# Attention: the shift of two of the four score rows moves from TensorE to VectorE, and one small table is loaded earlier

## The chip, the cores and the metric

The kernel runs on one core of one Trainium2 chip. A core has five engines that run side by side: TensorE (PE in the profile, with its weight loads as PEld), VectorE (DVE), ScalarE (ACT), GpSimd (POOL) and SyncE (SP, here only a queue that issues DMAs). They wait for each other on semaphores. TensorE writes its results into PSUM, eight banks of 512 float32 columns for each of 128 partitions. The metric is the device time of one execution in microseconds.

## The reference, cut to what matters

The model is two layers of four mixers side by side (mLSTM, differential attention, Mamba-2, HGRN2). The change touches the attention and the small gate stage ahead of the recurrences. What the attention computes:

```python
def diff_attend(q, k, v, lam):                      # 4 heads x 2 maps, 32 channels each
    s = jnp.einsum('bqhmd,bkhmd->bhmqk', q, k).astype(F32) * (DA_QK ** -0.5)
    p = jax.nn.softmax(s, axis=-1)
    w = p[:, :, 0] - lam * p[:, :, 1]
    return jnp.einsum('bhqk,bkhv->bqhv', w, v)
# 2048 latent queries see 2048 + 256 keys; in layer 0 the 256 context queries see the 256 context keys
```

In the gate stage of layer 0 the modulation vectors of layer 1, `silu(c) @ w_mod + b_mod`, are computed beside the gates.

## The kernel before, in words

All matrices are float32. The stages follow each other with barriers between them: modulation, projection, then for each layer gates, states, mixing, attention, output.

**Attention.** Queries are taken in groups of four tiles of 128 (four groups, and in layer 0 a fifth of two context tiles). Each group has two halves x (two heads each), so a half has four score rows r = 0 to 3 (two heads by two maps), whose 32 channels lie on four row groups of the TensorE array. A half is swept over 18 key tiles, one *step* i for each; a layer has 144 steps (148 in layer 0). Each step has two *half-steps* p, for rows 2p and 2p+1. The softmax needs the maximum of each query's scores, and the kernel computes the scores twice: a first pass (`maximum`, line L2448 through `scored`) writes scores with queries on the partitions, and VectorE reduces them (L2312); the second pass (`scores`, L2496) writes them transposed, keys on the partitions. The negated maxima are cut into three bf16 pieces (POOL, L2243 to L2246), turned by TensorE (L2474) and copied (L2381). They are then added to the second-pass scores inside PSUM by a small bf16 matmul with three rows (`shifted`, L2502). ScalarE applies exp (L2399), TensorE multiplies with V (`values`, L2514), and POOL adds the exponentials of a half over its key tiles (L2266), from which TensorE later makes the sums of the softmax.

**Order and queues.** Every engine's order is written out. TensorE's half-step is: the two second-pass scores, one first-pass job for a later half (two matmuls, on the other two row groups, into banks 6 and 7), the two shifts, then the two V products of the step before. Each matmul in float32 has two passes in the trace. First-pass jobs fill the half-steps of all but the last 21 to 23 steps of a layer. `Turns` keeps a semaphore for "full" and one for "free" of each PSUM bank, and hands the pairs (0, 1) and (2, 3) out in turn to the second-pass scores, to the turned maxima and to the extras (sums, turned sums, two turned accumulators, in four consecutive steps of each half). A job that takes one pair shifts the turn, so that the scores behind it get the pair of the half-step just before. Bank 6 and bank 7 have only one use, one buffer each for the first pass. The exponentials lie in a ring of four buffers (`PTB`), freed by V product and POOL.

**Gate stage.** SyncE issues the small inputs, then for layer 0 the bias row (L927), six weight blocks of 2 MB for layer 1's modulation (L930) and last the constant `pair` (L931). TensorE waits for both the bias row and `pair` (L1139) ahead of the first two of these products, and behind those stand the transposes of the scanned maxima M (L1145), from which the rest of the stage follows.

Of the kernel before, what the change touches and what calls it, by code (L numbers as in the profile page):

```python
# [22 lines left out]
ALU = mybir.AluOpType  # L23
# [3 lines left out]
P = 128  # L27
# [836 lines left out]
def gates(k, l):  # L864

    nc = k.nc
    with ExitStack() as c:
# [46 lines left out]
        with nc.Block() as block:  # L914
            @block.sync
            def _(sp):
# [1169 lines left out]
def attention(k, l):  # L2086
# [57 lines left out]
    with ExitStack() as c:  # L2144
# [11 lines left out]
        MT = two("MT", [P, QG * P], BF16)  # L2156
        AS = two("AS", [P, 2, QG * P])
        rd = k.sb(c, "rd", [P, QG, RG])
        om = two("om", [P, QG, DH])
# [14 lines left out]
                      "dve_step act_step pool_step lam_dot lam_exp ready mneg_ready mm_ready pv_done added acc_free sq_ready "  # L2174
                      "ssq_ready rstd_ready out_ready z_in0 z_in1 stored0 stored1")
        bk = Turns(k, c, uses)

        with nc.Block() as block:
# [31 lines left out]
            def _(gp):  # L2210
# [38 lines left out]
                for i in SLOTS:  # L2249
                    for x in due.get(i, []):  # L2250
                        pieces(x)
                    if 0 <= i < len(steps) and steps[i][1]:
                        x, n = steps[i]
                        w = groups[halves[x][0]][1] * P
                        for pr in range(2):
                            rs = slice(2 * pr, 2 * pr + 2)
                            for r in (2 * pr, 2 * pr + 1):
                                if n == 1:
                                    bk.freed(gp, ("st", i - 1, r))
                                bk.freed(gp, ("st", i, r))  # L2260
# [14 lines left out]
            def _(dve):  # L2275
# [12 lines left out]
                def maxima(x):  # L2288
                    nq, n = groups[halves[x][0]][1], len(groups[halves[x][0]][3])
                    if x:  # L2290
                        for j in range(2):
                            bk.freed(dve, (end[x], j))
                        dve.wait_ge(s["mm_ready"], x)
# [13 lines left out]
                def maximum(job):  # L2307
                    x, q, nn, a, pr = job[1:]
                    lo, hi = groups[halves[x][0]][3][a]
                    for j in range(2):  # L2310
# [55 lines left out]
            def _(act):  # L2366
# [11 lines left out]
                def turned(x):  # L2378
                    w = groups[halves[x][0]][1] * P
                    bk.wait(act, ("turn", x))  # L2380
                    bk.release(A(MT[x % 2][:, 0:w], bk["turn", x][:].bitcast(BF16)[:, 0:w], ACT.Copy), ("turn", x))  # L2381

                def accumulated(x, j):
                    w = groups[halves[x][0]][1] * P
# [5 lines left out]
                for i in SLOTS:  # L2390
                    for p in range(2):
                        if 0 <= i < len(steps):
                            w = groups[halves[steps[i][0]][0]][1] * P
                            if i >= PTB:
                                act.wait_ge(s["pv_done"], 2 * (i - PTB) + 1 + p)
                                act.wait_ge(s["added"], added[i - PTB] - 1 + p)
                            for r in (2 * p, 2 * p + 1):
                                bk.wait(act, ("st", i, r))
                                bk.release(A(PT[i % PTB][:, r, 0:w], bk["st", i, r][:, 0:w], ACT.Exp, scale=scale), ("st", i, r))  # L2399
                        if p == 0 and i in turn:  # L2400
                            turned(turn[i])
                        if i - 1 in last:
                            accumulated(steps[i - 1][0], p)
# [24 lines left out]
            def _(pe):  # L2428
# [48 lines left out]
                def maximum(job):  # L2477
                    x, q, nn, a, pr = job[1:]
                    lo, hi = groups[halves[x][0]][3][a]
                    for j in range(2):  # L2480
                        bk.take(pe, (job, j))
                        for i in range(nn):
                            ins = scored(bk[job, j], x, q + i, a, 2 * pr + j, i * (hi - lo))
                        bk.done(ins, (job, j))

                def scores(i, p):
# [6 lines left out]
                    for r in (2 * p, 2 * p + 1):  # L2493
                        bk.take(pe, ("st", i, r))
                        o_ = bk["st", i, r][:, 0:nq * P]
                        T(o_, QK[rows(r), 2 + a0, kt * P:(kt + 1) * P], QK[rows(r), a0, t0 * P:(t0 + nq) * P], start=True, stop=False)  # L2496

                def shifted(i, p):
                    x, n = steps[i]
                    nq = groups[halves[x][0]][1]  # L2500
                    for r in (2 * p, 2 * p + 1):
                        bk.done(T(bk["st", i, r][:, 0:nq * P], oneb[DQ * r:DQ * r + 3, :], MT[x % 2][DQ * r:DQ * r + 3, 0:nq * P],  # L2502
                                  start=False, stop=True), ("st", i, r))

                def values(i, j):
# [5 lines left out]
                    for m in range(2):  # L2511
                        r = 2 * j + m
                        bk.freed(pe, ("st", i, r))
                        ins = T(k.bank[4 + j][64 * m:64 * m + 64, 0:w], va[:, kts[n], 2 * halves[x][1] + j], PT[i % PTB][:, r, 0:w],  # L2514
# [28 lines left out]
                for i in SLOTS:  # L2543
                    for p in range(2):
                        if 0 <= i < len(steps):
                            scores(i, p)
                        if mx[i][p]:
                            maximum(mx[i][p])
                        if 0 <= i < len(steps):
                            shifted(i, p)  # L2550
                        if p == 0 and i in turn:
                            turned(turn[i])
                        if 0 < i <= len(steps):
                            values(i - 1, p)
                    for job in extras[i]:
                        {"sm": sums, "sr": turned_sums, "ot": heads}[job[0]](job)
# [204 lines left out]
```

## Time and profile before

| | us |
|---|---|
| median of three runs (lowest, highest) | 5933.59 (5918.35, 5942.54) |
| profiled execution: its own time | 5931.59 |
| profiled execution: span | 5929.7 |
| PE busy | 5450.2 (92%) |
| DVE busy | 2914.2 (49%) |
| POOL busy | 2308.2 (39%) |
| ACT busy | 1675.7 (28%) |
| the first-pass reductions L2312 | 654.5 (1016 instructions) |
| POOL sums L2266 | 1265.8 (548 instructions) |

The shares are means over stages with different limits. In the timeline rows below, the first column is the start in us, the second how long the group took, then engine, line, operation, output<-input, shapes, the count, and in brackets the idle time of the engine before it with what ended it. A matmul's end is modelled, so starts are compared, not ends.

### The profile page before, as it was taken

How to read it: one execution, taken by the hardware profiler on the slowest of the kernel's cores; microseconds unless marked ns; L12 is line 12 of the kernel's file. 1: busy time of each engine (PE TensorE's matmuls, PEld its weight loads, DVE VectorE, ACT ScalarE, POOL GpSimd, SP SyncE). 2: the span in 40 equal slices, each digit the busy share in tenths (PEclk: the TensorE clock that was granted, in tenths of full speed). 3: DMA queues.
4: the chain of work that ended last, by engine and by line, in shares of the span. 5: the costliest groups of instructions: out<-in, count | busy, mean ns of one | idle time of the engine just before them, and what ended most of it. 6: DMA issues, size and time to landing. Idle time of an engine off the chain costs nothing. (4 is left out here: it accounts for less than half of the span.)

```text
span 5929.7 us, 74508 instructions
## 1 busy us (share of the span) xinstructions
PE 5450.2 (92%) x26120; PEld 2867.8 (48%) x26120; DVE 2914.2 (49%) x4926; ACT 1675.7 (28%) x4031; POOL 2308.2 (39%) x1695
## 2 busy tenths in 40 slices
PE   5999999967888799998999999999688879999989
PEld 2445454436777433332445544544467763333334
DVE  1444545434777655551113455455557766555212
ACT  1111111111444244444002212212123333444411
POOL 0112211113444279998001111111234435999910
PEclk7999999986999899999999999999779988999989
DMA  6232322247222100000623333332462220000032
GB/s 237 88 103 97 103 99 99 96 159 225 83 95 97 64 1 8 8 6 7 245 104 109 103 99 103 99 101 93 140 192 92 85 79 24 5 4 8 5 126 87
DMA packets 380770, 530.62 MB, mean 89 GB/s; under 512 B 109073, under 2 KB 266569, under 8 KB 374065
## 3 DMA queue, kind: packets, MB, share of 16 engines
q1 hardware_dynamic: 354690, 453.12, 23.1%
q10 hardware_dynamic: 19728, 40.41, 1.8%
q0 software_dynamic: 6048, 33.11, 1.5%
q8 instruction: 182, 2.98, 0.2%
q14 instruction: 122, 0.99, 0.1%
HBM read 372.13 MB, written 154.08 MB: 89 GB/s over the span
## 5 line engine op out<-in xcount | busy, mean ns | idle before, releaser
L607 PE MATMUL psum<-group_W,projection_hT 128*128 128x512 f32 (+4 forms) x5016 | 1954.9, 547 | 5.9 <-DVE projection_hT L729 5.7
L607 PEld LDWEIGHTS psum<-group_W,projection_hT 128*128 128x128 f32 x5016 | 951.2, 191 | 973.5 <-issue 932.0
L2266 POOL TENSOR_TENSOR attention_PS<-attention_PS 128x1024 f32<-128x1024 f32 x548 | 1265.8, 2351 | 83.6 <-ACT attention_PS L2399 75.9
L2312 DVE TENSOR_REDUCE attention_mxp<-psum 128x1 f32<-128x512 f32 (+1 forms) x1016 | 654.5, 686 | 543.4 <-PE psum L2448 543.4
L459 POOL TENSOR_TENSOR projection_cx<-projection_cx,projection_cw 128x768 f32<-128x768 f32 x102 | 186.8, 1831 | 1688.5 <-DMA projection_cw<-in_ss_conv_w 1688.5
L2399 ACT ACTIVATE attention_PS<-psum 128x512 f32<-128x512 f32 (+1 forms) x1168 | 630.6, 592 | 719.4 <-PE psum L2502 701.5
L2448 PE MATMUL psum<-attention_QK 32*128 32x512 f32 (+1 forms) x2592 | 772.6, 612 | 9.1 <-DVE attention_mxp L2301 6.1
L2496 PE MATMUL psum<-attention_QK 32*128 32x512 f32 x2336 | 665.6, 643 | 0.0
L2514 PE MATMUL psum<-attention_PS,attention_va 128*64 128x512 f32 x2336 | 628.9, 617 | 0.0
L680 ACT ACTIVATE projection_ut<-psum 128x256 f32<-128x256 f32 (+2 forms) x322 | 127.3, 406 | 1417.9 <-PE psum L607 1406.7
L2632 PE MATMUL psum<-output_W,output_yT 128*128 128x512 f32 x1088 | 478.5, 599 | 21.1 <-DMA output_W<-in_w_out 21.1
L782 DVE TENSOR_SCALAR projection_e<-projection_e 128x256 f32<-128x256 f32 (+1 forms) x170 | 59.0, 347 | 848.5 <-ACT projection_e L692 848.5
L2496 PEld LDWEIGHTS psum<-attention_QK 32*128 32x128 f32 x2336 | 181.7, 185 | 445.6 <-issue 401.0
L2448 PEld LDWEIGHTS psum<-attention_QK 32*128 32x128 f32 x2592 | 304.8, 189 | 75.4 <-DVE attention_mxp L2301 42.2
L2632 PEld LDWEIGHTS psum<-output_W,output_yT 128*128 128x128 f32 x1088 | 206.6, 192 | 269.1 <-issue 247.2
L1593 POOL TENSOR_TENSOR mixing_Xk<-mixing_E,mixing_hkT 128x256 f32<-128x256 f32 x238 | 192.0, 807 | 312.9 <-ACT mixing_E L1660 305.5
L786 DVE RECIPROCAL projection_e<-projection_e 128x256 f32<-128x256 f32 (+1 forms) x136 | 292.8, 2153 | 4.7
L607 PE MATMUL psum<-projection_W,projection_hT 128*128 128x512 f32 (+3 forms) x712 | 294.4, 537 | 0.0
L2514 PEld LDWEIGHTS psum<-attention_PS,attention_va 128*64 128x64 f32 x2336 | 116.1, 135 | 354.2 <-issue 325.6
L1937 PE MATMUL psum<-mixing_mats,mixing_hg 128*128 128x128 f32 x1904 | 280.9, 292 | 0.0
L1660 ACT ACTIVATE mixing_E<-psum 128x512 f32<-128x512 f32 x238 | 141.5, 595 | 413.9 <-PE psum L1937 411.4
L1937 PEld LDWEIGHTS psum<-mixing_mats,mixing_hg 128*128 128x128 f32 x1904 | 235.4, 195 | 28.9 <-issue 0.9
(361 smaller groups left out, 6151.5 us busy)
## 6 DMA issues: line engine op xcount, KB each, us to landing
u<-projection_ut SPq DMA_DIRECT2D x240, 256.0 KB, 2.0
projection_cx<-xbc SPq DMA_DIRECT2D x306, 128.0 KB, 2.2
projection_cw<-in_ss_conv_w SPq DMA_DIRECT2D x102, 384.0 KB, 4.4
mixing_hg<-u SPq DMA_DIRECT2D x34, 1024.0 KB, 5.1
group_W<-in_w_in SPq DMA_DIRECT2D x8, 2316.0 KB, 18.8
output_y<-y SPq DMA_DIRECT2D x34, 512.0 KB, 4.5
group_W<-in_w_in POOLq DMA_DIRECT2D x6, 2316.0 KB, 28.7
xbc<-projection_ut SPq DMA_DIRECT2D x34, 384.0 KB, 2.4
```

Source lines behind the costliest of these rows:

```text
L459: st.then(TT(cx[:, 0:3], cx[:, 0:3], cw[:], ALU.mult))
L607: ins = nc.tensor.matmul(ps[n % RING][:, lo - c0:lo - c0 + w], hT[b][:, q], W[q][:, lo:lo + w], start=(q == 0), stop=(q == KT - 1))
L786: st.then(nc.vector.reciprocal(eb, eb))
L1593: G.tensor_tensor(skew(Xk[v % 2][:], 0, [[w, 2], [2 * w, P // w], [1, w]]), skew(E[v % 2][:], 0, [[256 + w, 2], [2 * w, P // w], [1, w]]), ...
L1937: ins = T(bk[job][:, i * P:(i + 1) * P], hcol(t, "hg_f", i * P, P), m, start=True, stop=True)
L2266: G.tensor_tensor(SA[x % 2][:, rs, 0:w], one[:, rs, 0:w], PT[i % PTB][:, rs, 0:w], ALU.add) \
L2312: bk.release(V.tensor_reduce(mxp[x % 2][:, q:q + nn, 2 * pr + j, a], bk[job, j][:, 0:nn * (hi - lo)].rearrange("p (q n) -> p q n", q=nn), ...
L2399: bk.release(A(PT[i % PTB][:, r, 0:w], bk["st", i, r][:, 0:w], ACT.Exp, scale=scale), ("st", i, r))
L2448: return T(out[:, at:at + hi - lo], QK[rows(r), a0, t * P:(t + 1) * P], QK[rows(r), 2 + a0, lo:hi], start=True, stop=True)
L2496: T(o_, QK[rows(r), 2 + a0, kt * P:(kt + 1) * P], QK[rows(r), a0, t0 * P:(t0 + nq) * P], start=True, stop=False)
L2514: ins = T(k.bank[4 + j][64 * m:64 * m + 64, 0:w], va[:, kts[n], 2 * halves[x][1] + j], PT[i % PTB][:, r, 0:w], start=(n == 0), stop=(n == ...
L2632: ins = nc.tensor.matmul(bk["o", n, a][:], yT[n % 2][:, q], W[:, q, a * 512:(a + 1) * 512], start=(q == 0), stop=(q == KT - 1))
```

## The change

Three edits. First, for rows 2 and 3 the small shift matmul is gone: at the end of the half before, TensorE spreads the negated maxima of these rows over all partitions (new `spread`, 2 matmuls a half), ScalarE copies them to a new table MB, and in each step VectorE adds MB to the scores from PSUM and writes the exponentials' buffer (new `lifted`, two adds a step); ScalarE then applies exp in place, from SBUF. Second, a first-pass job is one use of bank 6 that covers banks 6 and 7, and VectorE reduces both with one instruction. Third, `pair` is loaded ahead of the bias row and the weights.

```diff
                 if more:
+                    sp.dma_start(pair[:], k.x["c_pair"]).then_inc(s["bias_in"], 16)
                     sp.dma_start(brow[:], k.x["b_mod"][l + 1].unsqueeze(0)).then_inc(s["bias_in"], 16)
...
-                    sp.dma_start(pair[:], k.x["c_pair"]).then_inc(s["bias_in"], 16)
...
             if mx[i][p]:
-                uses += [((mx[i][p], j), 6 + j) for j in range(2)]
+                uses.append((mx[i][p], 6))
...
+            if p == 1 and i in turn:
+                u = next(pair)
+                uses += [(("mb", turn[i], j), u + j) for j in range(2)]
...
                 def maximum(job):                       # VectorE
                     x, q, nn, a, pr = job[1:]
                     lo, hi = groups[halves[x][0]][3][a]
+                    bk.wait(dve, job)
+                    bk.release(V.tensor_reduce(mxp[x % 2][:, q:q + nn, 2 * pr:2 * pr + 2, a].rearrange("p q r -> p r q"),
+                                               both(6, nn * (hi - lo)).rearrange("p j (q n) -> p j q n", q=nn),
+                                               AX.X, ALU.max), job)
+
+                def lifted(i):
...
+                    if steps[i][1] == 0:
+                        dve.wait_ge(s["mb_ready"], 2 * x + 2)
+                    if i >= PTB:
+                        dve.wait_ge(s["pv_done"], 2 * (i - PTB) + 2)
+                        dve.wait_ge(s["added"], added[i - PTB])
                     for j in range(2):
-                        bk.wait(dve, (job, j))
-                        bk.release(V.tensor_reduce(mxp[x % 2][:, q:q + nn, 2 * pr + j, a],
-                                                   bk[job, j][:, 0:nn * (hi - lo)].rearrange("p (q n) -> p q n", q=nn),
-                                                   AX.X, ALU.max), (job, j))
+                        bk.wait(dve, ("st", i, 2 + j))
+                        bk.release(V.tensor_tensor(PT[i % PTB][:, 2 + j, 0:w], bk["st", i, 2 + j][:, 0:w], MB[x % 2][:, j, 0:w],
+                                                   ALU.add), ("st", i, 2 + j))
...
                     for job in mx[i]:                   # VectorE, slot i
                         if job:
                             maximum(job)
+                    if 0 <= i < len(steps):
+                        lifted(i)
                     for x in due.get(i, []):
                         maxima(x)
...
+                            if p:                       # ScalarE
+                                for r in (2, 3):
+                                    bk.freed(act, ("st", i, r))
+                                    A(PT[i % PTB][:, r, 0:w], PT[i % PTB][:, r, 0:w], ACT.Exp, scale=scale) \
+                                        .then_inc(s["low_exp"], 1)
...
                 def maximum(job):                       # TensorE
                     x, q, nn, a, pr = job[1:]
                     lo, hi = groups[halves[x][0]][3][a]
+                    bk.take(pe, job)
                     for j in range(2):
-                        bk.take(pe, (job, j))
                         for i in range(nn):
-                            ins = scored(bk[job, j], x, q + i, a, 2 * pr + j, i * (hi - lo))
-                        bk.done(ins, (job, j))
+                            ins = scored(k.bank[6 + j], x, q + i, a, 2 * pr + j, i * (hi - lo))
+                    bk.done(ins, job)
...
-                        if 0 <= i < len(steps):
-                            shifted(i, p)
+                        if 0 <= i < len(steps) and p == 0:
+                            shifted(i)
```

TensorE, two half-steps in the middle of the first half of layer 0, before (L2496 second-pass scores, L2448 first pass, L2502 shifts, L2514 V products):

```order
L2496 MATMUL psum<-attention_QK 128x512 x2
L2448 MATMUL psum<-attention_QK 128x512 x2
L2502 MATMUL psum<-attention_MT,attention_oneb 128x512 x2
L2514 MATMUL psum<-attention_PS,attention_va 64x512 x2
L2496 MATMUL psum<-attention_QK 128x512 x2
L2448 MATMUL psum<-attention_QK 128x512 x2
L2502 MATMUL psum<-attention_MT,attention_oneb 128x512 x2
L2514 MATMUL psum<-attention_PS,attention_va 64x512 x2
```

The same place now (L2538 scores, L2490 first pass, L2556 shifts, L2571 V products):

```order
L2538 MATMUL psum<-attention_QK 128x512 x2
L2490 MATMUL psum<-attention_QK 128x512 x2
L2556 MATMUL psum<-attention_MT,attention_oneb 128x512 x2
L2571 MATMUL psum<-attention_PS,attention_va 64x512 x2
L2538 MATMUL psum<-attention_QK 128x512 x2
L2490 MATMUL psum<-attention_QK 128x512 x2
L2571 MATMUL psum<-attention_PS,attention_va 64x512 x2
```

Only the shifts of every second half-step are gone; nothing else of TensorE's order moved there.

VectorE in a half with extras, before (L2312 first-pass reductions, L2323 and L2324 the softmax sums, L2338 and L2341 the heads; four L2312 are one step):

```order
L2312 TENSOR_REDUCE attention_mxp<-psum 128x1 x32
L2323 RECIPROCAL psum<-psum 128x16
L2324 TENSOR_TENSOR attention_rd<-psum,attention_lmp 128x16
L2312 TENSOR_REDUCE attention_mxp<-psum 128x1 x4
L2338 TENSOR_TENSOR attention_om<-psum,attention_rd 128x256
```

VectorE now, around the end of a half's first-pass jobs (L2318 the merged reductions, L2333 the adds, L2301 the negated maxima):

```order
L2318 TENSOR_REDUCE attention_mxp<-psum 128x2x2 x2
L2333 TENSOR_TENSOR attention_PS<-psum,attention_MB 128x512 x2
L2301 TENSOR_REDUCE attention_mneg<-attention_mxp 128x16
L2318 TENSOR_REDUCE attention_mxp<-psum 128x2 x2
L2333 TENSOR_TENSOR attention_PS<-psum,attention_MB 128x512 x2
```

A step was four reductions; it is two, each of twice the size, and then two adds, ahead of whatever else VectorE does in that step.

SyncE in the gate stage of layer 0:

```order
 L925 DMA gates_pick<-in_c_pick 128x256
-L927 DMA gates_brow<-in_b_mod 1x3072
-L930 DMA gates_wm<-in_w_mod 128x8x512 x6
-L931 DMA gates_pair<-in_c_pair 128x2
+L927 DMA gates_pair<-in_c_pair 128x2
+L928 DMA gates_brow<-in_b_mod 1x3072
+L931 DMA gates_wm<-in_w_mod 128x8x512 x6
```

The 1 KB table went from behind 12 MB of weights to ahead of them.

## Rows read from the trace of the kernel before

**Rows 1.** Stretches in us, busy us (count) of PE, PEld, DVE, ACT, POOL; PE clock; DMA.

```profile
2098.00:2744.00 646.00, 644.16 (x3946) 228.53 (x3946) 337.92 (x580) 310.77 (x575) 611.80 (x291) 1.00 0.02 5
1500.00:1900.00 400.00, 353.11 (x3181) 293.88 (x3180) 297.70 (x613) 161.02 (x533) 169.48 (x208) 1.00 0.28 93
```

**Rows 2.** Timeline of one step in mid-half, PE, PEld and DVE.

```profile
2402.74 0.70 PE L2496 MATMUL psum<-attention_QK 32*128 32x512 f32 x2
2403.93 1.29 DVE L2312 TENSOR_REDUCE attention_mxp<-psum 128x1 f32<-128x512 f32 x2 [1.02 <-PE psum L2448]
2405.28 0.18 PEld L2448 LDWEIGHTS psum<-attention_QK 32*128 32x128 f32 x1
2407.34 0.70 PE L2496 MATMUL psum<-attention_QK 32*128 32x512 f32 x2
```

**Rows 3.** Half-steps without a first-pass job; POOL's sums; TensorE's waits for POOL's pieces.

```profile
2736.73 0.70 PE L2496 MATMUL psum<-attention_QK 32*128 32x512 f32 x2
2741.30 0.70 PE L2496 MATMUL psum<-attention_QK 32*128 32x512 f32 x2
...
2443.43 6.97 POOL L2266 TENSOR_TENSOR attention_PS<-attention_PS 128x1024 f32<-128x1024 f32 x3
...
  POOL attention_MM L2246: 11.5, 8
```

**Rows 4.** Timeline of the gate stage of layer 0, and landing of its weights.

```profile
1254.18 21.25 SPq L930 DMA_DIRECT2D gates_wm<-in_w_mod  x6
DMA to landing us min/median/max: 8.5/19.1/19.8
1276.47 0.23 DVE L992 CAST gates_idb<-all_ident 128x128 bf16<-128x128 f32 x1
1290.10 1.91 PE L1121 MATMUL psum<-gates_brow,gates_orow 1*32 1x512 f32 x2 [22.34 <-DMA gates_pair<-in_c_pair]
1297.92 1.31 PE L1145 MATMUL psum<-all_ident,gates_M 36*128 36x36 f32 x18
```

**Rows 5.** Timeline of a half-step in which no bank is waited for.

```profile
2454.67 0.70 PE L2448 MATMUL psum<-attention_QK 32*128 32x512 f32 x2
2455.85 0.69 DVE L2312 TENSOR_REDUCE attention_mxp<-psum 128x1 f32<-128x512 f32 x1 [2.00 <-PE psum L2448]
2456.12 1.09 ACT L2399 ACTIVATE attention_PS<-psum 128x512 f32<-128x512 f32 x2 [0.72 <-PE psum L2502]
```

**Rows 6.** Timeline of the attention's prologue: reductions over two banks.

```profile
2050.83 1.22 DVE L2301 TENSOR_REDUCE attention_mxp<-psum 128x2 f32<-128x1024 f32 x1
2051.96 1.22 DVE L2301 TENSOR_REDUCE attention_mxp<-psum 128x2 f32<-128x1024 f32 x1
2052.10 0.19 PEld L2448 LDWEIGHTS psum<-attention_QK 32*128 32x128 f32 x2 [0.83 <-DVE attention_mxp L2301]
```

**Rows 7.** Lines of DVE: count, ns minimum/median/maximum, starts, forms.

```profile
L1814 DVE TENSOR_TENSOR mixing_sP<-psum,mixing_Pm x68: 668/684/694, 1450.3 to 4842.8; 128x512 f32<-128x512 f32 x68
L1762 DVE TENSOR_TENSOR mixing_Xq<-mixing_E,mixing_hqT x238: 407/419/2032, 1439.5 to 4857.6; 128x256 f32<-128x256 f32 x119
```

**Rows 8.** Timeline: around steps with extras, around a turn, the sum of squares.

```profile
2449.07 0.70 PE L2496 MATMUL psum<-attention_QK 32*128 32x512 f32 x2
2470.42 0.70 PE L2496 MATMUL psum<-attention_QK 32*128 32x512 f32 x2
...
2430.36 0.70 PE L2496 MATMUL psum<-attention_QK 32*128 32x512 f32 x2
2432.98 0.71 PE L2496 MATMUL psum<-attention_QK 32*128 32x512 f32 x2
...
2479.91 1.21 DVE L2362 TENSOR_REDUCE attention_ssq<-attention_sq 128x16 f32<-128x1024 f32 x1
```

**Rows 9.** Timeline of the first, slow half-steps of layer 0's attention.

```profile
2073.84 1.22 PE L2448 MATMUL psum<-attention_QK 32*128 32x512 f32 x1 [0.75 <-DVE attention_mxp L2312]
2075.95 0.69 DVE L2312 TENSOR_REDUCE attention_mxp<-psum 128x1 f32<-128x512 f32 x1 [1.57 <-PE psum L2448]
```

More of the change, by code:

```diff
@@ L2157, in attention @@
         AS = two("AS", [P, 2, QG * P])
+        MB = two("MB", [P, 2, QG * P])
         rd = k.sb(c, "rd", [P, QG, RG])
@@ L2174, in attention @@
                       "dve_step act_step pool_step lam_dot lam_exp ready mneg_ready mm_ready pv_done added acc_free sq_ready "
-                      "ssq_ready rstd_ready out_ready z_in0 z_in1 stored0 stored1")
+                      "ssq_ready rstd_ready lifted low_exp mb_ready out_ready z_in0 z_in1 stored0 stored1")
         bk = Turns(k, c, uses)
+        both = lambda bank, w: k.psum[:, 512 * bank:512 * bank + 1024].rearrange("p (j n) -> p j n", j=2)[:, :, 0:w]
         with nc.Block() as block:
@@ L2256, in _ @@
                             rs = slice(2 * pr, 2 * pr + 2)
[L2257 to L2260, printed above, removed]
+                            if pr:
+                                gp.wait_ge(s["low_exp"], 2 * i + 2)
+                            else:
+                                for r in range(2):
+                                    if n == 1:
+                                        bk.freed(gp, ("st", i - 1, r))
+                                    bk.freed(gp, ("st", i, r))
                             if n == 1 and x >= 2:
@@ L2290, in maxima @@
                     if x:
-                        for j in range(2):
-                            bk.freed(dve, (end[x], j))
+                        bk.freed(dve, end[x])
                         dve.wait_ge(s["mm_ready"], x)
@@ L2381, in turned, with spread @@
                     bk.release(A(MT[x % 2][:, 0:w], bk["turn", x][:].bitcast(BF16)[:, 0:w], ACT.Copy), ("turn", x))
+                def spread(x):
+                    w = groups[halves[x][0]][1] * P
+                    if x >= 2:
+                        for j in range(2):
+                            bk.freed(act, ("st", last[x - 2], 2 + j))
+                    for j in range(2):
+                        bk.wait(act, ("mb", x, j))
+                        bk.release(A(MB[x % 2][:, j, 0:w], bk["mb", x, j][:, 0:w], ACT.Copy), ("mb", x, j))
+                    for j in range(2):
+                        bk.freed(act, ("mb", x, j))
+                        act.sem_inc(s["mb_ready"], 1)
                 def accumulated(x, j):
@@ L2393, in _ @@
                             w = groups[halves[steps[i][0]][0]][1] * P
[L2394 to L2397, printed above, removed]
+                            if p:
[3 more added lines that the diff above has]
+                                        .then_inc(s["low_exp"], 1)
+                            elif i >= PTB:
+                                act.wait_ge(s["pv_done"], 2 * (i - PTB) + 1)
+                                act.wait_ge(s["added"], added[i - PTB] - 1)
+                            for r in range(2) if p == 0 else ():
                                 bk.wait(act, ("st", i, r))
@@ L2401, in _ @@
                             turned(turn[i])
+                        if p == 1 and i in turn:
+                            spread(turn[i])
                         if i - 1 in last:
@@ L2495, in scores, with spread, shifted @@
                         o_ = bk["st", i, r][:, 0:nq * P]
-                        T(o_, QK[rows(r), 2 + a0, kt * P:(kt + 1) * P], QK[rows(r), a0, t0 * P:(t0 + nq) * P], start=True, stop=False)
-                def shifted(i, p):
+                        ins = T(o_, QK[rows(r), 2 + a0, kt * P:(kt + 1) * P], QK[rows(r), a0, t0 * P:(t0 + nq) * P],
+                                start=True, stop=(p == 1))
+                        if p:
+                            bk.done(ins, ("st", i, r))
+                def spread(x):
+                    bk.freed(pe, ("turn", x))
+                    w = groups[halves[x][0]][1] * P
+                    for j in range(2):
+                        r = 2 + j
+                        bk.take(pe, ("mb", x, j))
+                        bk.done(T(bk["mb", x, j][:, 0:w], oneb[DQ * r:DQ * r + 3, :], MT[x % 2][DQ * r:DQ * r + 3, 0:w],
+                                  start=True, stop=True), ("mb", x, j))
+                def shifted(i):
                     x, n = steps[i]
                     nq = groups[halves[x][0]][1]
-                    for r in (2 * p, 2 * p + 1):
+                    for r in range(2):
                         bk.done(T(bk["st", i, r][:, 0:nq * P], oneb[DQ * r:DQ * r + 3, :], MT[x % 2][DQ * r:DQ * r + 3, 0:nq * P],
@@ L2554, in _ @@
                             values(i - 1, p)
+                        if p == 1 and i in turn:
+                            spread(turn[i])
                     for job in extras[i]:
```

7 lines of the change are left out of this document (6 added, 1 removed).

## The prediction, as put on record before the changed kernel was run

> **What bounds the kernel now.** I first read the page's busy shares, then a table by stretches, since the shares are means over stages. In the attention of layer 0 TensorE is busy 644 of 646 us at full clock and POOL 612 of 646 [rows 1]. Both are candidates, and a busy PE is not yet a bound, since its ends are modelled. The timeline of one step decides. The scores of a half-step start at 2402.74. VectorE begins its two reductions at 2403.93, 1.19 later, and ends them 1.29 later at 2405.22; the first-pass weights for bank 7 of the next half-step are loaded at 2405.28, 0.25 behind the scores there (2407.34 less a half-step of 2.30 is 2405.03); the next scores follow 2.06 after that, at 2407.34 [rows 2]. From 2402.74 to 2407.34 are two half-steps and 4.60 us, and the chain 1.19 + 1.29 + 0.06 + 2.06 = 4.60 closes it. So the step is set by a loop of TensorE and VectorE over the single buffers in banks 6 and 7. TensorE's own work is almost as long: without first-pass jobs, where no bank is waited for, a step takes 2741.30 - 2736.73 = 4.57, so 2.29 a half-step [rows 3]. POOL's sums are 2.31 apart (6.97 for three, less 2.35 for the last, over two), two in each of 17 of 18 steps: 4.36 a step [rows 3], the floor below both.
>
> In the gate stage of layer 0 TensorE stands 22.34 us until `pair` lands [rows 4].
>
> **The change part by part.**
>
> *TensorE.* 292 steps lose one pair of shifts. A half-step held by the first pass is 2.06 from that first pass to the next scores, shifts or not [rows 2]; without shifts this is all there is, 2.06 instead of 2.29, so TensorE's step is 4.35. The spreading (36 matmuls in all) hides behind the holds of the turn steps below.
>
> *The loop over banks 6 and 7.* Both banks are now taken together and freed together. First-pass start to reduction start is 2455.85 - 2454.67 = 1.18 where both banks are written at once [rows 5]. A reduction over two banks takes 1.22, and the matmul that waited started 0.05 behind its end (2050.83 + 1.22 = 2052.05, then 2052.10) [rows 6]. So one first pass follows the other by at least 1.18 + 1.22 + 0.05 = 2.45, in both half-steps: 4.90 a step. TensorE comes to its first pass after 2.06 and waits 0.39 each time. What the removed shifts give back lies inside this wait. Against 4.59, the mean of the steps now, a plain step is 0.31 longer.
>
> *VectorE.* It takes a second two-bank reduction 1.13 behind the first [rows 6]. For the add from PSUM with one SBUF operand the nearest row is one of the same shape, 0.68 [rows 7]; start to start I take 0.61, as for two reductions of 512 (1.29 less 0.68 [rows 2]). Count from the first pass of p = 1: reduction at 1.18, adds at 2.31 and 2.92, engine free at 3.53. The next reduction is due at 2.45 + 1.18 = 3.63. The adds fit with 0.10 to spare, and their results are there at 3.00 and 3.61.
>
> The Trainium skill, *VectorE: DVE Perf Modes*, Rules for kernel authors, says of chained operations to keep their count down rather than their semaphores. The rows agree on the engine's own time, 1.13 for a pair instead of 1.22. By that rule alone the loop would be 0.07 shorter and the attention some 18 us faster. By the rows the first bank is freed 0.6 later than before, and the loop is longer, not shorter.
>
> *Steps with extras.* Behind each job that takes one bank pair, the next scores get the pair that the adds of the half-step before must free. Before, ScalarE did that early enough. Now the second row's scores start at 3.61 + 0.06 = 3.67, the first pass behind them at 3.68 instead of 2.45, and the next first pass at 3.68 + 2.45 = 6.13. Four such steps are 24.5 us, before 2470.42 - 2449.07 = 21.35 [rows 8]: +3.2, six times a layer (halves 0 to 5). VectorE's extra work there has until 3.68 + 1.18 = 4.86 and hides.
>
> *Turn steps.* The turned and the spread maxima take pairs too. The scores of p = 1 now need the pair whose exp ScalarE does behind the in-place ones: those start at 3.06 and 3.67, the next two 0.49 apart (1.09 for two less 0.60 [rows 5]), so 4.16 and 4.65, done 5.25, first pass at 5.32. Then 6.13 as above. Two steps: 11.45; before, 2 x 4.59 and 0.32 for the turn (2432.98 - 2430.36 less 2.30) are 9.5 [rows 8]. +1.95, six times a layer.
>
> *The sum of squares* on VectorE delays the next reduction: 3.53 + 1.21 against 3.63, +1.1, three times a layer [rows 8]. The reduction to the negated maxima is shorter still and left out.
>
> *Per layer.* Of 123 to 125 steps with first-pass jobs, 24 have extras, 12 belong to turns and some 87 are plain: 87 x 0.31 + 6 x 3.2 + 6 x 1.95 + 3 x 1.1 = 27.0 + 19.2 + 11.7 + 3.3 = 61. Two layers: +122.
>
> *Steps without first pass* (44 in all) take 4.57; TensorE could do 4.35, POOL's floor is 4.36: 0.2 x 44 = -9; bounds 0 and -15.
>
> *Start of each layer.* TensorE's matmuls there take twice as long, for nine half-steps. First pass to reduction is 2.11 and the next first pass 0.75 behind the reduction's start, 2.86 [rows 9]. Now 2.11 + 1.27 = 3.38: +0.52 x 9 x 2 = +10; bounds +5 and +20.
>
> *Waits for POOL's pieces* before the turn, 11.5 us in 8 [rows 3]: a step of 4.90 leaves POOL 0.3 of rest and more in the held ones, so it is less behind. -6; bounds 0 and -11.
>
> *Gate stage.* TensorE is free at 1290.10 - 22.34 = 1267.8; the first weights land by 1254.2 + 8.5 = 1262.7, the others up to 1290. The first two products (1290.10 to 1297.92, 7.8 us) end at about 1276, and VectorE has M ready at 1276.7, so L1145 goes from 1297.92 to 1276.7 and the rest after it [rows 4]. -21; bounds -15 and -24. Nothing hides it: a barrier ends the stage.
>
> *ScalarE* does as many exps as before, 2 us in 4.9, and the V products come at 4.90 + 1.05, while the in-place exps end at 3.67 + 0.60: cost 0. *POOL* waits for them too; four buffers are 19 us of steps and cover its backlog: 0.
>
> **Sum**, against the profiled execution's 5931.6 (span 5929.7; 0.03% below the runs' median of 5933.6): +122 - 9 + 10 - 6 - 21 = +96, so 6028 us.
>
> **The rivals.**
>
> A, *TensorE's relief counts.* For: PE is busy 99.7% of the stretch [rows 1]. Against: the chain of 4.60 closes without the shifts. It needs a first-pass loop under 2.18, so a two-bank reduction under 0.95, where the rows say 1.22. Then each of 292 steps falls to POOL's floor, 4.59 - 4.36 = 0.2: -60, and the gates' -21: 5850 us. 7%.
>
> B, *the adds are slow beside POOL.* In the mixing stage the VectorE operation with two SBUF inputs has a median of 419 ns and a maximum of 2032 beside a working POOL; the one with one PSUM input stays within 668 to 694 [rows 7]. At twice their time, 1.2 each, VectorE would be free at 4.7 where the reduction is due at 3.63: +1.1 for each of 174 plain steps, +1.2 for each of 60 held ones. 96 + 191 + 72: 6290 us. 6%. The Trainium skill, *GPSIMD Engine Reference*, Key points, puts this contention on VectorE instructions with two SBUF inputs or in a two-port mode. The add has one input in PSUM, so by it B doesn't happen, and rows 7 agree.
>
> C, *only the plain steps lengthen*, because the held pairs are free in time (VectorE would have to have done the adds by 2.1). 5931.6 + 54 - 9 + 10 - 6 - 21: 5960 us, no change that can be told. 9%.
>
> D, *the clock.* TensorE will wait 0.39 in 2.45. If its matmuls fell back to the pace at a layer's start, the loop would be 3.38: +0.93 x 2 in 246 steps, 6480 us. Against: the mixing stage holds clock 1.00 with PE busy 353 of 400 [rows 1]. 4%.
>
> **How the numbers follow.** What can be told from no change is 0.5%: outside 5904 to 5963. Forecast 74%, so slower (forecast, B, D) 84%, same (C) 9%, faster (A) 7%. The forecast's own terms can be off by a third, the held steps most (62 of the 122): 5985 to 6075. The range goes down to C's side and up by as much again: 5965 to 6090, which leaves out A, B, D and some of C.
>
> **What would show it.** Right: plain first passes 2.45 apart, TensorE's waits there ended by VectorE's reduction in both half-steps; scores behind extras waiting for an add; the add at 0.68; POOL with rests in the attention, ended by ScalarE; no 22 us wait in the gate stage; each attention about 60 us longer. Wrong: plain steps of 4.35 to 4.4 (A), adds well over 0.7 (B), scores behind extras on time (C), a granted clock below 1.00 in mid-attention (D).

## The result, and the profile after

| | us, median (lowest to highest) | runs |
|---|---|---|
| kernel before | 5933.59 (5918.35 to 5942.54) | 3 |
| changed kernel | 6025.68 (6022.71 to 6028.76) | 3 |

The ratio is 1.0161, 95% interval [1.0141, 1.0181]: slower by 1.6%. The profiled execution of the changed kernel took 6028.76 us with a span of 6027.1; before, 5931.59 and 5929.7. The difference of the spans, 97.4 us, splits by stage (start of one stage's loads to the start of the next's, read from the timelines): gate stage of layer 0 from 83.9 to 65.0, attention from 808.3 to 867.9 and from 793.4 to 853.8, all the rest -3.7 together. So the attention pays 120 us and the gate stage gives 19 back.

The table by stretches of the changed kernel, with the columns of [rows 1]:

```profile
2098.00:2744.00 646.00, 633.68 (x3438) 214.89 (x3440) 458.82 (x566) 298.89 (x545) 559.08 (x268) 1.00 0.02 5
```

In the same stretch TensorE does 3438 matmuls instead of 3946 (fewer in a step, and fewer steps), at full clock, and is still drawn as busy 634 of 646 us. VectorE rises from 338 to 459 busy, POOL falls from 612 to 559: POOL, the floor of the kernel before, now rests. The page's costliest groups of the attention (busy, mean ns | idle before, its main releaser):

```profile
L2274 POOL TENSOR_TENSOR attention_PS<-attention_PS 128x1024 f32<-128x1024 f32 x548 | 1269.8, 2350 | 188.0 <-ACT attention_PS L2432 99.6
L2318 DVE TENSOR_REDUCE attention_mxp<-psum 128x2 f32<-128x1024 f32 (+1 forms) x508 | 622.6, 1226 | 396.7 <-PE psum L2490 389.5
L2538 PE MATMUL psum<-attention_QK 32*128 32x512 f32 x2336 | 700.6, 642 | 20.7 <-DVE attention_PS L2333 20.6
```

POOL's sums (L2274) wait for ScalarE; the scores (L2538) wait for an add of VectorE. The line of the adds, with minimum, median and maximum, and who waited for it:

```profile
L2333 DVE TENSOR_TENSOR attention_PS<-psum,attention_MB x584: 412/680/693, 2079.9 to 5743.3; 128x512 f32<-128x512 f32 x192, 128x256 f32<-128x256 f32 x3
...
  PEld psum L2538: 48.4, 110
  PE psum L2538: 20.6, 48
```

The add costs what [rows 7] gave for its twin in the mixing stage, and never more than 693 ns beside a busy POOL. Now the timeline of the middle of layer 0's first half, first through a held stretch, then a plain one; it answers to [rows 2, 5, 8]:

```profile
2395.43 1.23 DVE L2318 TENSOR_REDUCE attention_mxp<-psum 128x2 f32<-128x1024 f32 x1 [1.23 <-PE psum L2490]
2396.57 1.28 DVE L2333 TENSOR_TENSOR attention_PS<-psum,attention_MB 128x512 f32<-128x512 f32 x2
2397.30 1.29 PE L2538 MATMUL psum<-attention_QK 32*128 32x512 f32 x3 [0.33 <-DVE attention_PS L2333]
2399.09 1.23 DVE L2318 TENSOR_REDUCE attention_mxp<-psum 128x2 f32<-128x1024 f32 x1
2401.55 1.23 DVE L2318 TENSOR_REDUCE attention_mxp<-psum 128x2 f32<-128x1024 f32 x1 [1.23 <-PE psum L2490]
2402.69 1.28 DVE L2333 TENSOR_TENSOR attention_PS<-psum,attention_MB 128x512 f32<-128x512 f32 x2
2402.83 0.70 PE L2490 MATMUL psum<-attention_QK 32*128 32x512 f32 x2
2404.01 1.23 DVE L2318 TENSOR_REDUCE attention_mxp<-psum 128x2 f32<-128x1024 f32 x1
2405.29 0.70 PE L2490 MATMUL psum<-attention_QK 32*128 32x512 f32 x2
```

Plain: the first pass starts at 2402.83 and the reduction 1.18 later; that takes 1.23, and the next first pass starts at 2405.29, 0.05 behind its end: 2.46 a half-step, in both halves of the step. Held: between 2395.43 and 2399.09 there are 3.66, because the scores at 2397.30 stand until an add has emptied their bank. The turn has two delays in a row. First a turn like most, then one of the two in this layer in which TensorE also waits for POOL's pieces of the maxima:

```profile
2256.94 1.23 DVE L2318 TENSOR_REDUCE attention_mxp<-psum 128x2 f32<-128x1024 f32 x1
2259.81 1.23 DVE L2318 TENSOR_REDUCE attention_mxp<-psum 128x2 f32<-128x1024 f32 x1 [1.64 <-PE psum L2490]
2261.78 1.20 PE L2538 MATMUL psum<-attention_QK 32*128 32x512 f32 x3 [0.72 <-DVE attention_PS L2333]
2263.48 1.23 DVE L2318 TENSOR_REDUCE attention_mxp<-psum 128x2 f32<-128x1024 f32 x1 [1.25 <-PE psum L2490]
...
2352.92 1.23 DVE L2318 TENSOR_REDUCE attention_mxp<-psum 128x2 f32<-128x1024 f32 x1
2353.61 0.40 PE L2516 MATMUL psum<-attention_idb,attention_MM 128*128 128x128 bf16 x4 [0.73 <-POOL attention_MM L2251]
2356.20 1.23 DVE L2318 TENSOR_REDUCE attention_mxp<-psum 128x2 f32<-128x1024 f32 x1 [2.06 <-PE psum L2490]
2358.17 1.20 PE L2538 MATMUL psum<-attention_QK 32*128 32x512 f32 x3 [0.76 <-DVE attention_PS L2333]
2359.87 1.23 DVE L2318 TENSOR_REDUCE attention_mxp<-psum 128x2 f32<-128x1024 f32 x1 [1.25 <-PE psum L2490]
```

In the turn at 2256.94 the reductions are 2.87 and then 3.67 apart instead of 2.45; the second of these holds a wait of the scores for an add. In the turn at 2352.92 POOL's pieces are late as well (the wait of 0.73), and the first of the two is 3.28. Last, the gate stage, which answers to [rows 4]:

```profile
1254.27 0.43 SPq L927 DMA_DIRECT2D gates_pair<-in_c_pair  x1
1262.82 3.87 PE L1102 MATMUL psum<-all_ident,gates_spread 128*36 128x128 f32 x20 [1.33 <-ACT gates_R L1053]
1269.25 1.04 PE L1121 MATMUL psum<-gates_brow,gates_orow 1*32 1x512 f32 x2
1277.62 0.23 DVE L992 CAST gates_idb<-all_ident 128x128 bf16<-128x128 f32 x1
1277.90 1.31 PE L1145 MATMUL psum<-all_ident,gates_M 36*128 36x36 f32 x18 [2.93 <-DVE gates_idb L992]
```

The first products start at 1269.25 with no wait for a DMA, and L1145 at 1277.90.

### The profile page after: what moved, and what is told of

It is laid out like the page before. It is cut to its first block and busy times, and to the rows that moved or that the text cites. A ratio compares the mean times of both kernels' runs of the same rounds, so it can differ in the third digit from the quotient of the medians.

```text
span 6027.1 us, 73588 instructions
## 1 busy us (share of the span) xinstructions
PE 5528.8 (92%) x25572; PEld 2857.2 (47%) x25572; DVE 3229.2 (54%) x5002; ACT 1710.2 (28%) x4067; POOL 2312.5 (38%) x1695
## 5 line engine op out<-in xcount | busy, mean ns | idle before, releaser
L2274 POOL TENSOR_TENSOR attention_PS<-attention_PS 128x1024 f32<-128x1024 f32 x548 | 1269.8, 2350 | 188.0 <-ACT attention_PS L2432 99.6
L2318 DVE TENSOR_REDUCE attention_mxp<-psum 128x2 f32<-128x1024 f32 (+1 forms) x508 | 622.6, 1226 | 396.7 <-PE psum L2490 389.5
L2538 PE MATMUL psum<-attention_QK 32*128 32x512 f32 x2336 | 700.6, 642 | 20.7 <-DVE attention_PS L2333 20.6
L2490 PE MATMUL psum<-attention_QK 32*128 32x512 f32 (+1 forms) x2592 | 667.0, 614 | 20.2 <-DVE attention_mxp L2318 13.7
L2571 PE MATMUL psum<-attention_PS,attention_va 128*64 128x512 f32 x2336 | 628.2, 616 | 0.0
L2432 ACT ACTIVATE attention_PS<-attention_PS 128x512 f32<-128x512 f32 (+1 forms) x584 | 356.4, 627 | 753.8 <-DVE attention_PS L2333 753.8
L2333 DVE TENSOR_TENSOR attention_PS<-psum,attention_MB 128x512 f32<-128x512 f32 (+1 forms) x584 | 371.4, 677 | 128.0 <-PE psum L2538 121.8
L2538 PEld LDWEIGHTS psum<-attention_QK 32*128 32x128 f32 x2336 | 198.3, 184 | 481.2 <-issue 415.5
L2439 ACT ACTIVATE attention_PS<-psum 128x512 f32<-128x512 f32 (+1 forms) x584 | 311.5, 585 | 51.4 <-PE psum L2556 47.5
L2571 PEld LDWEIGHTS psum<-attention_PS,attention_va 128*64 128x64 f32 x2336 | 116.1, 135 | 394.3 <-issue 366.1
L2490 PEld LDWEIGHTS psum<-attention_QK 32*128 32x128 f32 x2592 | 206.0, 190 | 124.3 <-DVE attention_mxp L2308 41.2
```

The costliest lines, as they stand in the source:

```text
L2318: bk.release(V.tensor_reduce(mxp[x % 2][:, q:q + nn, 2 * pr:2 * pr + 2, a].rearrange("p q r -> p r q"), both(6, nn * (hi - lo)).rearrange( ...
L2333: bk.release(V.tensor_tensor(PT[i % PTB][:, 2 + j, 0:w], bk["st", i, 2 + j][:, 0:w], MB[x % 2][:, j, 0:w], ALU.add), ("st", i, 2 + j))
L2432: A(PT[i % PTB][:, r, 0:w], PT[i % PTB][:, r, 0:w], ACT.Exp, scale=scale) \
L2490: return T(out[:, at:at + hi - lo], QK[rows(r), a0, t * P:(t + 1) * P], QK[rows(r), 2 + a0, lo:hi], start=True, stop=True)
L2538: ins = T(o_, QK[rows(r), 2 + a0, kt * P:(kt + 1) * P], QK[rows(r), a0, t0 * P:(t0 + nq) * P], start=True, stop=(p == 1))
```

## The experiments

All are measured against the kernel before, on the chip on which they ran. The step times are the median distance from the weight load of one step's first scores to the next one's in layer 0, read from the trace of each. "Turn" is the last step of a half, in which the maxima are turned, "behind" the step after it, and "heads" are the two steps with the turned accumulators.

| kernel | us | ratio, 95% interval | plain | sums | turned sums | heads | turn | behind |
|---|---|---|---|---|---|---|---|---|
| before | | | 4.60 | 5.59 | 5.18 | 5.29 | 4.93 | 4.59 |
| changed | 6025.7 | 1.0161 [1.0141, 1.0181] | 4.91 | 5.91 | 6.11 | 6.12 | 6.38 | 5.07 |
| gates only | 5914.3 | 0.9975 [0.9965, 0.9984] | 4.60 | 5.59 | 5.18 | 5.29 | 4.93 | 4.59 |
| attention only | 6045.6 | 1.0190 [1.0173, 1.0207] | 4.91 | 5.91 | 6.11 | 6.12 | 6.38 | 5.07 |
| gates, merged banks | 5966.0 | 1.0058 [1.0041, 1.0075] | 4.91 | 5.91 | 5.16 | 5.25 | 5.10 | 4.73 |
| gates, adds, banks apart | 5989.2 | 1.0093 [1.0076, 1.0110] | 4.68 | 5.67 | 5.86 | 6.06 | 6.31 | 5.11 |
| changed, half the columns | 5931.7 | 0.9989 [0.9979, 0.9999] | 4.36 | 5.36 | 5.07 | 5.48 | 5.38 | 4.89 |
| banks apart, adds around | 6083.5 | 1.0245 [1.0226, 1.0264] | 5.26 | 6.25 | 5.89 | 6.08 | 5.61 | 6.27 |
| banks apart, adds first | 6176.6 | 1.0402 [1.0385, 1.0420] | 5.86 | 6.85 | 5.45 | 6.03 | 6.21 | 5.83 |

**The two parts alone.** In the first kernel only the load is moved, in the second only that is undone:

```
+ sp.dma_start(pair[:], ...)        # ahead of brow and the six weight loads
...
- sp.dma_start(pair[:], ...)        # was behind them
```

> The kernel before with the pair matrix loaded ahead of the weights, and nothing of the attention. If the gates edit and the attention edits add up (the profiles: gate stage 83.9 to 65.0 us, attention +59.6 and +60.4): gate stage near 65, both attention stages at 808 and 793, in all 5934 - 19 = 5915 (5908 to 5922). Rival, that the earlier end of the gate stage is waited away in a later stage or that part of the -18.9 came from the attention edits: above 5925.

> The changed kernel with the pair matrix loaded last again, so the attention edits alone. If they add up: attention stages at 868 and 854, gate stage back at 84, in all 6026 + 19 = 6045 (6038 to 6052). Rival, that they don't add: 6025 to 6035.

Measured: 0.9975 is -15 us on 5934, with an interval from -21 to -9; the other way, 1.0190 less 1.0161 is 17 us. In the trace of the first the gate stage takes 65.2 and the attention 807.7 and 794.9, as before. The parts add up, and neither needs the other. The first is the only version here with all of the computation that is faster than the kernel before, by a quarter of a per cent. The stages of the second are not compared, as its profiled execution (6069) was 23 us above the next of its runs; its steps are those of the changed kernel.

**Merged banks without the adds.** Edit to the gates-only kernel, on VectorE and in the same way on TensorE:

```
-  for j in range(2):
-      bk.wait(dve, (job, j))
-      bk.release(V.tensor_reduce(... bk[job, j] ...), (job, j))
+  bk.wait(dve, job)
+  bk.release(V.tensor_reduce(... both(6, ...) ...), job)
```

> Gates edit and the merged banks of the first pass (one wait, one take, one reduction over two banks), without VectorE's adds: all four shifts are on TensorE as before, ScalarE reads every score row from its bank. Theory, that the chain of first-pass products (1.17 us) and their one reduction (1.226 us), two times a step, sets the plain step: 4.90 us as in the changed kernel, with 95 and 93 such steps 0.31 above 4.60, some 29 us a layer; steps with extras between 0 and 0.5 longer than before (24 a layer, some 6 us), since nothing there waits for VectorE's adds; no gain in steps without a first pass. In all 5915 + 70 = 5985 (5970 to 5997). Rival, that the adds on VectorE (0.68 us, two a step) are what lengthens the step: plain steps at 4.60 and 5915.

Measured: 5966, 52 us above the gates-only kernel and just below my range. VectorE has no add in these rows, and the reductions are as far apart as in the changed kernel:

```profile
2379.45 1.23 DVE L2311 TENSOR_REDUCE attention_mxp<-psum 128x2 f32<-128x1024 f32 x1 [1.23 <-PE psum L2447]
2381.91 1.23 DVE L2311 TENSOR_REDUCE attention_mxp<-psum 128x2 f32<-128x1024 f32 x1 [1.23 <-PE psum L2447]
2384.36 1.23 DVE L2311 TENSOR_REDUCE attention_mxp<-psum 128x2 f32<-128x1024 f32 x1 [1.23 <-PE psum L2447]
```

2.46 and 2.45: the joint loop alone makes the plain step of 4.91, and the rival is out. Without the adds, and what comes with them (the spreading, the exps in place), the turned sums, heads and turns are not held: they are at 5.16, 5.25 and 5.10. That it is the adds on which the scores wait there is read from the changed kernel's trace (the 110 and 48 waits above). The step with the sums, though, is 5.91 here too, so its +0.32 belongs to the loop and not to a held pair. I had forecast 70 us. Of these the steps with extras got some 10 too much (12, and they grew by 2.2 in both layers) and the plain ones 6 (58, and they grew by 52).

**Adds without merged banks.** The reverse of the edit above, in the changed kernel.

> The changed kernel with the first pass in two banks that are taken, waited for and reduced apart as before; VectorE's adds and the relief of TensorE stay. Theory: without the joint chain a plain step is no longer 4.90 but 4.40 to 4.75 (VectorE's own work a step is 4 reductions and 2 adds, some 4.0 us; TensorE's without two shifts 4.35), while the steps with extras, where the score rows 2 and 3 are held until VectorE's adds, which stand behind the extras' reductions, stay about 0.8 us above before (30 a layer, some 24 us), and start and end of the attention keep their +9 and +5 of the two layers. With plain steps at 4.67: 5915 + 48 + 14 + 13 - 7 = 5983 (5950 to 6000). Rival, that the adds lengthen the plain step: 4.90 and 6020 to 6030. Rival, that the relief of TensorE comes through in plain steps (4.35): 5935 or below.

Measured: 5989, plain steps 4.68, extras held as forecast. The plain step is longer than the 4.60 of before, although TensorE has less to do and the two banks come free apart as they did. VectorE's rows of one step show why:

```profile
2405.38 1.29 DVE L2320 TENSOR_REDUCE attention_mxp<-psum 128x1 f32<-128x512 f32 x2 [0.97 <-PE psum L2492]
2406.59 1.28 DVE L2335 TENSOR_TENSOR attention_PS<-psum,attention_MB 128x512 f32<-128x512 f32 x2
2407.78 1.28 DVE L2320 TENSOR_REDUCE attention_mxp<-psum 128x1 f32<-128x512 f32 x2
2410.05 1.29 DVE L2320 TENSOR_REDUCE attention_mxp<-psum 128x1 f32<-128x512 f32 x2 [0.99 <-PE psum L2492]
```

From 2405.38 to 2407.78 VectorE works without a rest: two reductions, two adds, 2.40. The other half-step is the loop, 2.27. The sum is 4.67. Against the gates-only kernel the adds cost 70 us by the ratios, the merge 49, both together 110. Some 12 of the 70 arise in two turns of each layer in which POOL's pieces come late: with the step behind these turns take 14.2 to 14.6 instead of 11.42, which the medians of the table don't show. In the gates-only kernel such turns cost 4.

**The reduction made short.** To the changed kernel, one edit: the reduction reads the first half of its columns, so that the maxima leave out half of the keys.

```
-  both(6, ...).rearrange("p j (q n) -> p j q n", q=nn),
+  both(6, ...).rearrange("p j (q n) -> p j q n", q=nn)[:, :, :, 0:(hi - lo) // 2],
```

> The changed kernel, but the merged reduction of the first pass reads only the first half of the columns of its two banks (half of the keys are left out of the maxima; nothing else changes). Theory: the plain step is the chain 2 x (1.17 of products + the reduction + 0.05). With the reduction at about 0.69 (a reduction over 512 columns took 0.68) the chain is 2 x 1.91 = 3.8 and no longer last; TensorE's 4.35 and POOL's 4.36 are then, so that the removed shifts count: plain steps at 4.40 (4.35 to 4.45), held steps 0.5 shorter since the adds start 0.54 earlier. From 6026: - 0.5 x 188 - 0.5 x 60 = - 124, so 5902 (5880 to 5925), below the kernel with the gates edit alone. Rival, that the adds or their waits hold the plain step: 4.57 to 4.70 and 5935 to 5955.

Measured: 5932, 94 us faster than the changed kernel by the medians (102 by the ratios), and 30 slower than I expected, which is outside my range. The mechanism holds: once the reduction is short (0.69), the plain step falls to 4.36, which is POOL's floor of [rows 3] and TensorE's time without two shifts. The relief of TensorE was there all along in these steps; the loop hid it.

The profiled execution can't split the missing 30 us, as it was the slowest of ten (5944.9). What it shows is where time went beside the plain steps. The steps with a first pass are 123 us shorter in the two layers, where I expected 124, though two of these turns in each layer are late and take 23 in all more than the others. From a third late turn of layer 0 on, behind the last first pass, seven steps take 62 us instead of the changed kernel's 34, most of it at half the clock. Some 10 us more lie outside these steps and are not explained. The rows of two late turns:

```profile
PE psum L2516 <- POOL attention_MM L2251: 9.6, 3, 4.0
...
2326.23 0.61 PE L2516 MATMUL psum<-attention_idb,attention_MM 128*128 128x128 bf16 x4 [3.73 <-POOL attention_MM L2251]
2674.97 0.40 PE L2516 MATMUL psum<-attention_idb,attention_MM 128*128 128x128 bf16 x4 [1.84 <-POOL attention_MM L2251]
2676.66 2.08 PE L2538 MATMUL psum<-attention_QK 32*128 32x512 f32 x4
...
2328.00:2330.00 2.00, 2.00 (x10) 0.52 (x8) 0.00 (x0) 0.00 (x0) 2.00 (x2) 0.50 0.00 0
2332.00:2334.00 2.00, 1.97 (x12) 0.69 (x10) 0.77 (x2) 1.79 (x4) 2.00 (x2) 1.00 0.00 0
2400.00:2600.00 200.00, 195.36 (x1172) 57.19 (x1168) 112.95 (x193) 102.47 (x187) 190.13 (x94) 0.99 0.02 6
2680.00:2700.00 20.00, 20.00 (x48) 4.46 (x48) 2.73 (x5) 7.92 (x15) 17.95 (x8) 0.50 0.00 0
2700.00:2720.00 20.00, 20.00 (x50) 3.91 (x48) 2.58 (x4) 6.02 (x11) 10.09 (x5) 0.50 0.00 1
2730.00:2732.00 2.00, 2.00 (x6) 0.29 (x4) 0.69 (x2) 0.00 (x0) 0.94 (x1) 0.50 0.00 0
```

These are TensorE's wait for POOL's pieces in layer 0 up to 2760 (9.6 us in three), the first and the last of them in the timeline, and six stretches. POOL, now without rests, is late with the pieces at these turns. Behind the wait at 2674.97 the granted clock is 0.50, which is 1.2 GHz, up to 2732, and steps there take 8.25 us instead of 4.35. Behind the longer wait at 2326.23 it is 0.50 too, but 1.00 again from 2332. Why it stayed down so long in one place is not shown. The two late turn steps earlier in the layer took 11.13 and 10.84. So POOL comes next behind the loop, and where the clock falls behind one of its waits, that costs more than the wait itself.

**The adds in another place.** Two edits to the kernel with the banks apart:

```
-  maximum(p = 0); maximum(p = 1); add(row 2); add(row 3)
+  maximum(p = 0); add(row 2); maximum(p = 1); add(row 3)      # around
+  maximum(p = 0); add(row 2); add(row 3); maximum(p = 1)      # first
```

> As the kernel with separate banks and adds, but VectorE does the add of score row 2 ahead of the reductions of the second half-step and the add of row 3 behind them, instead of both behind. There (plain steps of 4.68, reductions 2.40 and 2.27 apart) the 2.40 is VectorE without a rest: two reductions 1.29 and two adds 1.28. Theory: held steps are set by when the last add is done. That is 0.45 to 0.6 earlier, so steps behind extras fall from 5.86 and 6.06 to about 5.5, and turn steps by as much; plain steps stay near 4.69, as 0.15 goes to the other half-step. In all 5989 - 0.5 x 48 = 5965 (5950 to 5980). Rival, that the held steps have another cause (exp in place on ScalarE, or POOL): they stay at 5.9 to 6.1 and the time at 5985 to 5993.

> As the kernel with separate banks and adds, but VectorE does both adds ahead of the reductions of the second half-step. Theory: that reduction then starts some 0.8 later than its data are there, and TensorE's next first pass with it: plain steps 5.2 to 5.5 instead of 4.68, while the held steps all but vanish (extras' steps no longer than 0.7 above plain ones). In all 5989 + 0.66 x 188 - 1.0 x 48 = 6065 (6030 to 6100). Rival, that the adds fit in VectorE's rest of 0.97 before that reduction: plain steps at 4.60 to 4.75 and 5940 to 5960.

Measured: 6083 and 6177, so both are slower than either theory said, and the first expectation fell outright. The plain step goes 4.68, 5.26, 5.86: each add that is put ahead of the reductions comes out in full, 0.58 and 0.60, where I had allowed 0.15 for one. VectorE's rows of the first of them:

```profile
2417.30 1.29 DVE L2320 TENSOR_REDUCE attention_mxp<-psum 128x1 f32<-128x512 f32 x2
2420.06 0.69 DVE L2335 TENSOR_TENSOR attention_PS<-psum,attention_MB 128x512 f32<-128x512 f32 x1 [1.47 <-PE psum L2543]
2420.67 1.28 DVE L2320 TENSOR_REDUCE attention_mxp<-psum 128x1 f32<-128x512 f32 x2
2421.86 0.68 DVE L2335 TENSOR_TENSOR attention_PS<-psum,attention_MB 128x512 f32<-128x512 f32 x1
2422.56 1.29 DVE L2320 TENSOR_REDUCE attention_mxp<-psum 128x1 f32<-128x512 f32 x2
```

VectorE's rest of 1.47 lies ahead of the add, which waits for scores that TensorE finishes at nearly the same time as the first-pass products. The rest can't take the add in: the reductions come 0.61 behind it, and the loop through them grows by as much. The steps with turned sums and heads stayed at 5.89 and 6.08, against 5.86 and 6.06. The turn steps fell from 6.31 to 5.61, but the step behind each rose from 5.11 to 6.27, so the two together went from 11.42 to 11.88: the hold moved by a step. The four late turns of the kernel with both adds behind are gone here (with the step behind, one turn of twelve takes 13.3, the others 11.88). The last add ends 2.48 behind the moment at which VectorE's data are there (2421.86 + 0.68 - 2420.06), with both adds behind the reductions 2.49 (2406.59 + 1.28 - 2405.38): the work in between is the same, so this order does not bring its end forward. That is the theory's reading; that nothing else takes part in these steps the run does not show. Of the three places the one that the change uses, behind the reductions, is the best (tried with the banks apart).

## Why the prediction was right, and where its terms were off

It said 6028 (5965 to 6090) and slower at 84%; measured were 6025.7 and 1.0161. By its own steps:

- *The loop over banks 6 and 7.* Right: 2.46 a half-step measured, 2.45 forecast, TensorE waiting for VectorE in both. The merged kernel shows it by itself. The Trainium skill, *VectorE: DVE Perf Modes*, Rules for kernel authors, asks for fewer operations in a chain; here the two-bank reduction is 1.23 against 1.29 for the pair, and the kernel with only that merge is 49 us slower, since both banks come free together. The measurement decides.
- *VectorE.* Right: the add takes 0.68 and fits in plain steps with the merged banks. With the banks apart it would not have (2.40 in a half-step of 2.30).
- *Steps with extras.* The mechanism was right, the size a bit high: three of four steps are 6.11 to 6.12 (forecast 6.13), but the one with the sums is only 5.91. They cost 17.5 and 17.0 us in the two layers, 34.5 where 38.4 stood.
- *Turn steps.* Right: 6.38 and, behind it, 5.07 make 11.45, as forecast, and the two distances of 2.87 and 3.67 in the rows above are its 5.32 - 2.45 and 3.68.
- *The sum of squares.* The three steps with it in a layer, otherwise plain, take 5.91: 5.91 - 4.91 = 1.0, forecast 1.1.
- *Steps without first pass.* Forecast -9, measured -7: the step itself is 4.35 as forecast, but the three or four turns among them give nothing.
- *Start of each layer.* Forecast +10; to the first scores it is 78.7 to 81.2 in layer 0 and 76.5 to 81.6 in layer 1, together +7.7, and the reductions there are 3.41 apart (3.38 forecast).
- *Waits for POOL's pieces.* The size was about right, though the reading was not: the 11.5 us in 8 of [rows 3] are four late turns, each counted once for the weight load and once for the matmul. Against the other turns these four took 6.1 us more. In the changed kernel two are late, by 0.4 and 0.2, which makes -5.5 where -6 stood. All steps with a first pass together, these waits included, grew by 114 in the two layers, where 122 - 6 = 116 stood.
- *Gate stage.* Mis-sized: -18.9 in the profile, -15 and -17 in the two comparisons of medians, and -21 in the sum. L1145 waited for VectorE's cast (1277.62 + 0.23) and came at 1277.90, where the sum had M ready at 1276.7; so it moved by 20.0 and not 21.2. TensorE's twenty transposes at 1262.82 took 3.87 (18 of them 2.14 in the kernel before), at a granted clock of 0.50 from 1263 to 1265, where it was 1.00 before, and the last weights landed 1.9 later (1291.8 against 1289.9). Which of these delayed the rest was not tried.
- *The end of the attention* was not in the sum: from the last scores to the next stage's loads 26.5 became 27.9, and 25.0 became 28.8, in all +5.2. What makes it was not tried. It happens to fill the place of the terms that came out smaller, so that the total lies within 3 us of the forecast is in part luck.

Of the rivals, A needs a reduction below 0.95, and the changed kernel has 1.23. In the kernel with half the columns it is 0.69, and plain steps are 4.36, as A has them; where between 0.69 and 1.23 the threshold lies was not tried. A's time of 5850 did not come with it (5932), as the held steps stay and late turns are added. B is out: 693 ns at most, beside a POOL busy 559 of 646; the Trainium skill, *GPSIMD Engine Reference*, Key points, names contention only for VectorE instructions with two SBUF inputs or in a two-port mode, and the add has one input in PSUM. The trace agrees. C, only longer plain steps, is out here, since the turned sums, heads and turns are held; it is what the kernel with the merged banks alone has (5966), in which nothing is freed by an add. D did not happen in the changed kernel (granted clock 1.00).

## What to carry to other kernels

When an engine looks full, close the loop of waits in one step before taking work off it: here 4.60 closed over two buffers and a reduction, so TensorE's two matmuls less bought nothing in the plain steps, while what was merged and added on VectorE cost 110 us. Merging two short operations also merges the moments at which their buffers come free, and a single-buffered loop grows by the part that used to overlap. Ask of each buffer which engine frees it now, since handing a bank from a ScalarE that is half idle to a queue behind VectorE's reductions cost about as much as the longer loop (with the banks apart 27 us in steps with extras and 30 around the turns, late ones included; the loop 52 in plain steps).

## What the runs showed of the hardware

- After a wait of TensorE of 1.84 us in the half-column kernel the granted clock was 0.50 up to 2732, over 50 us, and steps of 4.35 took 8.25. After one of 3.73 us in the same kernel it was 1.00 again some 6 us later. In layer 0 of the changed kernel TensorE's scores wait 24 times for an add, for up to 0.8 us, and its clock stays at 1.00.
- The gate stage varies by 6.5 us between kernels that don't differ there (65.2 gates only, 64.0 merged banks, 70.5 banks apart). In its stretch from 1300 to 1310 the granted clock was 0.67 in the second and 0.50 in the third.
